# Reordering the recurrent units of a hybrid decoder trunk, with three of their chunks in three rounded passes

**Profiler page.** The page is one execution under the profiler, slowest core; times in us unless marked ns, Lnnn a source line. Parts: engine busy times, 40 slices in busy tenths (PEclk is TensorE's granted clock), DMA queues, the critical chain, the costliest instruction groups (busy, mean ns, idle before and its releaser), DMA issues.

```text
span 2041.9 us, 31711 instructions
## 1 busy us (share of the span) xinstructions
PE 2009.5 (98%) x12826; PEld 1658.8 (81%) x12826; DVE 1498.4 (73%) x1492; ACT 1175.0 (58%) x1067; POOL 54.2 (3%) x56
## 2 busy tenths in 40 slices
PE   8998999999999999999999999999999999999998
PEld 8888989999999978889987677777777777777775
DVE  4767565666645646754868898888988888888887
ACT  4536444433334427434557777677767767677775
POOL 0200010000000020011000000000000000000000
PEclk9999999999999989999999999999999999999999
DMA  7523224555554523223459999899989999999995
GB/s 306 180 92 122 104 104 147 181 186 186 186 186 154 185 100 137 86 90 115 170 186 369 372 356 368 328 368 370 358 342 355 367 364 363 343 354 369 361 366 196
DMA packets 70790, 503.93 MB, mean 247 GB/s; under 512 B 8320, under 2 KB 8576, under 8 KB 9984
## 3 DMA queue, kind: packets, MB, share of 16 engines
q1 hardware_dynamic: 69792, 499.03, 65.5%
q10 hardware_dynamic: 864, 2.95, 0.4%
HBM read 500.90 MB, written 1.05 MB: 246 GB/s over the span
## 4 chain that ended last, share of the span: by engine, by line
PE 58%; DVE 1%; ACT 0%; issue 0%; DVEq 0%
PE g L510 38%; PE m L510 19%; PE m L1233 1%; DVE ring_low L2161 0%; PE m L560 0%; PE m L796 0%; DVE arena L2069 0%; DVE h L2481 0%; PE g L995 0%; DVE rstd L2479 0%; PE m L1226 0%; DVE h L2183 0%; DVE rep L2186 0%; DVE arena L2051 0%; ACT L1341 0%
## 5 line engine op out<-in xcount | busy, mean ns | idle before, releaser
L2216 DVE TENSOR_TENSOR ring_low<-ring,we_high 128x2048 fp32r<-128x2048 f32 x336 | 765.2, 2289 | 122.4 <-ACT we_high L1618 121.8
L1618 ACT ACTIVATE we_high<-ring 128x2048 fp32r<-128x2048 f32 x334 | 640.8, 1919 | 269.8 <-PE g L510 170.0
L510 PE MATMUL g<-we_high,hg_high 128*96 128x512 f32 x896 | 355.8, 397 | 0.0
L510 PE MATMUL g<-ring_low,hg_high 128*96 128x512 f32 x896 | 353.0, 394 | 0.0
L510 PE MATMUL g<-we_high,hg_low 128*96 128x512 f32 x896 | 352.1, 393 | 0.0
L510 PE MATMUL g<-h_high,ring_low 128*128 128x256 f32 x1232 | 345.1, 282 | 0.0
L510 PEld LDWEIGHTS g<-h_high,ring_low 128*128 128x128 f32 x1232 | 231.3, 189 | 0.0
L510 PE MATMUL g<-h_low,w_high 128*128 128x256 f32 x720 | 200.4, 282 | 0.0
L510 PE MATMUL g<-h_high,w_high 128*128 128x256 f32 x720 | 200.2, 281 | 0.0
L510 PEld LDWEIGHTS g<-we_high,hg_low 128*96 128x96 f32 x896 | 144.3, 161 | 63.3
L510 PEld LDWEIGHTS g<-we_high,hg_high 128*96 128x96 f32 x896 | 144.7, 161 | 58.7
(11 more groups left out here) (328 smaller groups left out, 3160.4 us busy)
## 6 DMA issues: line engine op xcount, KB each, us to landing
ring<-stream SPq DMA_DIRECT2D x472, 1024.0 KB, 4.9
sw<-sw_in SPq DMA_DIRECT2D x1, 1088.0 KB, 11.0
sw<-sw_in ACTq DMA_DIRECT2D x1, 1088.0 KB, 9.1
x<-x_in SPq DMA_DIRECT2D x4, 256.0 KB, 4.2
out<-h ACTq DMA_DIRECT2D x4, 256.0 KB, 2.7
cc<-cc_in SPq DMA_DIRECT2D x1, 816.5 KB, 12.3
rep<-rep_in SPq DMA_DIRECT2D x1, 768.0 KB, 13.5
rep<-rep_in ACTq DMA_DIRECT2D x1, 768.0 KB, 8.1
```

The source lines that it names most:

```text
L510: return pe.matmul(o, a, b, start=start, stop=stop, skip_group_check=True)
L1618: A(we_high[n % 3][:, :], ring[:, slot, :], ACT.Copy).then_inc(high_ready, 1)
L2216: TT(ring_low[:, slot, :], ring[:, slot, :], we_high[n % 3][:, :], ALU.subtract).then_inc(low_ready, 1)
```

**Timings so far.**

- time, median of 3 (lowest, highest): 2040.57 us (2038.91, 2043.69)
- the profiled execution, its span: 2043.77 us, 2041.9 us
- granted clock over the span: 0.993
- PE busy: 2009.5 us (98%)
- DVE busy: 1498.4 us (73%)
- ACT busy: 1175.0 us (58%)
- one 128x2048 split: ACT copy, DVE subtraction: 1919 ns, 2289 ns
- chain that ended last, PE's share of the span: 58%

**Computes.**

```python
def mixer_rwkv7(zc, mix, w0, w2, a0, a2, g2, k_k, k_a, r_k, ln_g, ln_b):
    zc = zc + (token_shift(zc) - zc) * mix
    r, k, v, lw, la, lg = split_cols(zc, (512, 512, 512, 64, 64, 128))
    w_log = -softplus(-(w0 + tanh(lw) @ w2)) - 0.5
    decay = exp(-exp(w_log))
    a = sigmoid(a0 + la @ a2)
    g = sigmoid(lg) @ g2
    kk = k * k_k
    kk = kk / maximum(norm(kk, per head), 1e-12)
    k = k * (1.0 + (a - 1.0) * k_a)
    o = scan(rwkv7_step, s0, (r, decay, k, v, kk, kk * a))
    o = group_norm(o) * ln_g + ln_b + sum(r * k * r_k, per head) * v
    return o * g

branches = stack([y_a, y_b, y_c, y_d], axis=2)
proj = einsum('btkc,kcd->btkd', branches, w_branch)
merged = sum(sigmoid(z_g) * proj, axis=2)
x = x + merged @ w_out
```

**Patch.**

- The units of C are projected in the order 6, 2, 3, 0, 1, 4, 5 (low-rank inputs, keys, queries, values). The weight stream in memory keeps its order; the queue reads its chunks by a table for the mixers of both layers.
- Chunks 14, 15 and 18 of each layer are multiplied in three rounded passes, with their own high buffers; chunks 12, 13, 16 and 17 stay plain f32.
- The low-rank products for decay and rate, the decay's running sum and its exponentials, the scaled keys, their squares and the per-head sums are computed between chunks 15 and 18, where they stood behind chunk 18.
- Before the recurrence there are 11 quarters of the merge at the side, where there were 22; the following ones stand where they stood, and 11 more run after the recurrence.
- In D's rows, each quarter of chunk 14 stands ahead of its row, where it stood behind it.

```diff
--- before.py
+++ after.py
@@ -53,11 +53,13 @@
 FLOOR = 1e-24
 
 
+C_ORDER = [6, 2, 3, 0, 1, 4, 5]
 Z_UNITS = [("zg", 0), ("zg", 1), ("xbc", 0), ("xbc", 1), ("xbc", 2), ("xbc", 3), ("v", 0), ("v", 1), ("u", 0), ("u", 1),
-           ("b", 0), ("b", 1)] + [("c", i) for i in range(CT // 2)]
+           ("b", 0), ("b", 1)] + [("c", i) for i in C_ORDER]
 NZ = len(Z_UNITS)
 NS = 11
 N_SLOTS = 5
+SCAN_SPLIT = (14, 15, 18)
 HALF = 1024
 MERGE_ORDER = [0, 1, 3, 2]
 STEPS = 8
@@ -65,7 +67,7 @@
 
 MERGE_CHUNKS = [(_s, _u) for _s in range(STEPS - 2) for _u in range(3)] + [(6, 0), (6, 1), (7, 0), (7, 1), (6, 2), (7, 2)]
 
-SIDE = [("cw", 4), ("ss", 4), ("bo", 8), ("sr", 4), ("kt", 2)]
+SIDE = [("cg", 4), ("sr", 4), ("kt", 3)]
 for _c in range(2):
     SIDE += [(f"s1{_c}", 1), (f"s2{_c}", 1), (f"s3{_c}", 1)]
...
@@ -118,9 +120,9 @@
 
 M_USES = ([("norm1", 0), ("dt", 1), ("cb", 2), ("xt0", 3), ("xt1", 0), ("bt", 1), ("dtT", 2)]
           + [(f"row{i}", (3 + i) % 4) for i in range(4)]
-          + [("st", 3), ("yd0", 0), ("yd1", 1), ("a0", 2), ("a1", 3), ("dn", 0), ("b0", 1), ("b1", 2)]
-          + [("cw0", 3), ("cw1", 0), ("ca0", 1), ("ca1", 2), ("cg0", 3), ("cg1", 0), ("ss", 1),
-             ("bo0", 2), ("bo1", 3), ("vt0", 0), ("vt1", 1), ("sr0", 2), ("sr1", 3), ("kt", 0), ("nt", 1)])
+          + [("st", 3), ("yd0", 0), ("cw0", 1), ("ca0", 2), ("cw1", 3), ("ca1", 0), ("yd1", 1), ("a0", 2), ("a1", 3), ("dn", 0), ("b0", 1), ("b1", 2)]
+          + [("ss", 3), ("cg0", 0), ("cg1", 1), ("sr0", 2), ("sr1", 3), ("bo0", 0), ("bo1", 1),
+             ("vt0", 2), ("vt1", 3), ("kt", 0), ("nt", 1)])
 for _c in range(NCH):
     _r = 2 * _c + 1
     _r0 = _r + 1
...
@@ -284,8 +288,8 @@
         gg = tiles(11816, 4)
         oo = tiles(6144, 4)
         kept = small[:, 128:128 + L * CT].rearrange("p (l j) -> p l j", l=L)
-        w_log, c_sum, aa, kk = (tiles(20072 + i * 1024, 4) for i in range(4))
-        e_in, e_neg, e_ex = (tiles(7696 + i * 1024, 4) for i in range(3))
+        w_log, c_sum, aa, kk = (tiles(at, 4) for at in (26216, 27240, 9744, 23144))
+        e_in, e_neg, e_ex = (tiles(at, 4) for at in (7696, 8720, 22120))
         k2 = tiles(10792, 4)
         reset = area(8720, 1024)
...
@@ -483,7 +505,11 @@
                     sp.dma_start(early[:, :, :], counts[:, :, 0:EARLY]).then_inc(all_consts_in, 16)
                     sp.dma_start(rep[:, :], rep_in[0]).then_inc(layer_in, 16)
             turns = N_CHUNKS // RING
-            with sp.Fori(1, turns) as i:
+            mixers = (MIX1 + NZ + RING - 1) // RING
+            for n in range(RING, mixers * RING):
+                sp.wait_ge(chunks_used, n - RING + 1)
+                sp.dma_start(ring[:, n % RING, :], stream[placed(n)]).then_inc(landed[n % RING], 16)
+            with sp.Fori(mixers, turns) as i:
                 for s in range(RING):
 
                     sp.wait_ge(chunks_used, i * RING + (s - RING + 1))
...
@@ -646,21 +677,25 @@
                                             ident[0:H, 0:H])
                 fill(l, "dtT", last)
                 for i in range(4):
+                    project_quarter(l, 14, i)
                     m_free(pe, l, f"row{i}")
                     for j in range(2):
                         hd = 2 * i + j
                         last = mm(mb(f"row{i}")[:, j * T:(j + 1) * T], ident[0:H, hd:hd + 1].to_broadcast([H, P]), d_cs)
                     fill(l, f"row{i}", last)
-                    project_quarter(l, 14, i)
 
             def project_quarter(l, n, part):
 
                 unit, half = Z_UNITS[n], part // 2
                 if part == 0:
                     g_free(pe, l, unit)
-                w = chunk(chunk0(l) + n)
+                if part == 0:
+                    pe.wait_ge(scan_low_ready, scan_chunk(l, n))
+                low = ring_low[:, (chunk0(l) + n) % RING, :].rearrange("p (b m) -> p b m", b=BLK)
+                high = scan_w(n).rearrange("p (b m) -> p b m", b=BLK)
                 for k in range(4 * (part % 2), 4 * (part % 2) + 4):
-                    last = mm(gb(unit)[:, half * T:(half + 1) * T], w[:, DT * half + k, :], h[:, k, :], k == 0, k == DT - 1)
+                    last = three(gb(unit)[:, half * T:(half + 1) * T], high[:, DT * half + k, :], low[:, DT * half + k, :],
+                                 h_high[:, k, :], h_low[k // 4][:, k % 4, :], k == 0, k == DT - 1)
                 if part == 3:
                     last.then_inc(chunks_used, 1)
@@ -708,41 +743,41 @@
                 pe.wait_ge(S["pooled"], l + 1)
                 two_banks(l, "b", lambda j: sw[:, SW["pool"] + j * P:SW["pool"] + (j + 1) * P], lambda j: yB[:, j, :])
 
+            def low_rank(l, name, i):
+
+                rows, bank = (slice(0, 64) if name == "cw" else slice(64, P)), mb(f"{name}{i}")
+                for j in range(2):
+                    at = SW["w2a2"] + (2 * i + j) * P
+                    last = mm(bank[:, j * T:(j + 1) * T], sw[rows, at:at + P], zc[rows, 12, 1:T + 1])
+                fill(l, f"{name}{i}", last)
+
+            def mixer_c_decay(l):
+                pe.wait_ge(S["lora_ready"], 2 * (l + 1))
+                for name, i in (("cw", 0), ("ca", 0), ("cw", 1)):
+                    m_free(pe, l, f"{name}{i}")
+                    low_rank(l, name, i)
+
+            def mixer_c_rate(l):
+                m_free(pe, l, "ca1")
+                low_rank(l, "ca", 1)
+
             def mixer_c(l):
                 def side(point):
 
                     merge_quarters(l, *SIDE_AT[point])
 
-                side("cw")
-                pe.wait_ge(S["lora_ready"], 2 * (l + 1))
-                w2 = sw[0:64, SW["w2a2"]:SW["w2a2"] + 512]
-                a2 = sw[64:P, SW["w2a2"]:SW["w2a2"] + 512]
-                for i in range(2):
-                    m_free(pe, l, f"cw{i}")
-                    m_free(pe, l, f"ca{i}")
-                    for j in range(2):
-                        tc, mc = slice(j * T, (j + 1) * T), slice((2 * i + j) * P, (2 * i + j + 1) * P)
-                        last = mm(mb(f"cw{i}")[:, tc], w2[:, mc], zc[0:64, 12, 1:T + 1])
-                        if j:
-                            fill(l, f"cw{i}", last)
-                        last = mm(mb(f"ca{i}")[:, tc], a2[:, mc], zc[64:P, 12, 1:T + 1])
-                        if j:
-                            fill(l, f"ca{i}", last)
                 two_banks(l, "cg", lambda j: sw[:, SW["g2"] + j * P:SW["g2"] + (j + 1) * P], lambda j: zc[:, 13, 1:T + 1])
-                side("ss")
-                pe.wait_ge(S["krsq"], l + 1)
-                pe.wait_ge(S["by_head_ready"], 1)
-                head_sums(l, "ss", tmp1)
-                side("bo")
-                pe.wait_ge(S["rk_ready"], l + 1)
-                two_banks(l, "bo", lambda j: heads, lambda j: tmp2[:, j, :])
-
-                for c in range(NCH):
-                    turn(l, f"vt{c}", [zc[:, 8 + j, 1 + c * P:1 + (c + 1) * P] for j in range(4)])
-                side("sr")
+                side("cg")
                 pe.wait_ge(S["spread_ready"], l + 1)
                 pe.wait_ge(S["sr_ready"], l + 1)
                 over_heads(l, "sr")
+                side("sr")
+                pe.wait_ge(S["rk_ready"], l + 1)
+                two_banks(l, "bo", lambda j: heads, lambda j: tmp2[:, j, :])
+                for i in range(CT // 2):
+                    g_done(pe, l, ("c", i))
+                for c in range(NCH):
+                    turn(l, f"vt{c}", [zc[:, 8 + j, 1 + c * P:1 + (c + 1) * P] for j in range(4)])
                 side("kt")
                 pe.wait_ge(S["ab_ready"], l + 1)
                 turn(l, "kt", [ka[:, j, 0:P] for j in range(4)])
@@ -1287,12 +1322,17 @@
                 project(l, 15, 16)
                 mixer_d_states(l)
                 mixer_d_out(l, 0)
+                mixer_c_decay(l)
                 project(l, 16, 17)
+                mixer_c_rate(l)
                 mixer_d_out(l, 1)
                 mixer_a(l)
                 project(l, 17, 18)
                 mixer_d_norm(l)
                 mixer_b(l)
+                pe.wait_ge(S["krsq"], l + 1)
+                pe.wait_ge(S["by_head_ready"], 1)
+                head_sums(l, "ss", tmp1)
                 project(l, 18, NZ)
                 mixer_c(l)
                 merge(l)
@@ -1373,6 +1413,13 @@
                         continue
                     q.add(ins, g_drained[G_PLAN[unit][0]])
 
+            def scan_high(l, n):
+
+                c = chunk0(l) + n
+                act.wait_ge(landed[c % RING], 16 * (c // RING + 1))
+                act.wait_ge(chunks_used, c - 3 if n > 14 else chunk0(l))
+                A(scan_w(n), ring[:, c % RING, :], ACT.Copy).then_inc(scan_high_ready, 1)
+
             def mixer_d_dt(l):
...
@@ -1400,10 +1460,21 @@
                 drain(l, "st", A(st[:, :, :], mb("st")[:, :].rearrange("p (g n) -> p g n", g=2), ACT.Copy))
                 act.wait_ge(S["seg_ready"], NCH * l + 2)
                 q.add(A(mT[:, :, :], seg[:, :, :], ACT.Exp), S["seg_exp"])
```

(147 more changed lines are left out.)

**Estimate beforehand.** The prediction took TensorE, busy for 98% of the span, to bound the kernel. Passes, waits, clock and new waits summed as -5.5 - 10.5 - 3 + 2.5 = -16.5 us, so 2024 us, 2015 to 2034 us 8 times in 10.

**Outcome.** New time over old: 0.9872, so faster.

The changed kernel took 2014.95 us (median of 4 executions, 2014.51 to 2015.15) against 2040.69 us for the kernel before beside it: a ratio of 0.9872, 95% interval 0.9855 to 0.9889, so 25.7 us less. The forecast was 2024 us.

The account below looks back on a forecast made before the run.

Parts of the forecast that it names:

- Moving decay, keys and key norms beside chunks 14 to 18: In both layers, TensorE's waits for low-rank sigmoids, bonus product and normalized keys were to vanish: 10.5 us less.
- The quarters of the merge taken from that place and run after the recurrence: The 11 quarters of the merge moved behind the recurrence were to cost the same there.
- Three passes for six chunks: Chunks 14, 15 and 18 of each layer were to take 0.9 us less each, six times: 5.5 us less.
- New waits and the row order: Extra splits on VectorE and ScalarE, and D's last row without its following quarter: 1 to 1.5 us a layer, 2.5 us more.
- the scaled states and the first masked block may come late: After D's last row, no longer followed by a quarter of chunk 14; counted within 2.5 us of new waits.
- The clock: Dips to 0.51 and 0.64 of full speed after TensorE's waits should go: 2.5 to 3.5 us less, 3 in the sum.

**Why the prediction was right in its direction and wrong in its size.**

The change made the kernel 25.7 us faster (2040.69 to 2014.95 us); the forecast was 16.5 us, 2024 us, with a range down to 2015 us, and the time fell just below it. The main cause of the gain is that TensorE no longer waits for branch C's preparation: with the reordered units and the moved preparation alone the kernel took 2027.9 us, 14.6 us less. Step by step:

**Moving decay, keys and key norms beside chunks 14 to 18: right, and the main cause.** The forecast said that TensorE's waits behind chunk 18, 5.3 us a layer, and the two falls of the clock after them would go, 13.5 us in all. With the move alone, the three chunks in plain f32 and D's rows ahead of their quarters as before, the gain was 14.6 us (9.2 to 19.6 us). Its trace shows 11.5 us less of waits, of which the forecast ones are 10.4 us, and the two falls gone, 3.4 us. The quarters of the merge taken from that place and run after the recurrence left no cost that shows beside these two terms, as said.

**Three passes for six chunks: right, a little small.** Forecast 5.5 us. The starts of the chunks in the traces give 6.4 us, and the changed kernel put back to plain f32 took 2022.86 us, with a span 6.1 us longer at nearly the same clock. What the forecast did not see is that the passes gave 2.3 us (-0.2 to 4.9 us) when they were put into the kernel before by themselves. Their high buffers lie over buffers of the merge, ScalarE stood 2.1 us in layer 0 and 3.1 us in layer 1 before it could fill those, and the low-rank sigmoid behind it came late: a new wait of 1.7 and 2.6 us on TensorE, 1.9 us more of waits in all. The remaining loss went with a lower clock, a mean of 0.993 or less in eight of ten executions. In the changed kernel the sigmoid stands ahead of those copies.

**New waits and the row order: wrong, in sign. This is the step that failed.** D's rows are four small products of branch D; the diff puts a quarter of chunk 14 ahead of each, where it stood behind. The forecast took 2.5 us for new waits, from the extra splits on VectorE and ScalarE and because D's last row is no longer followed by a quarter: "the scaled states and the first masked block may come late". Neither came late. The one new wait is for the reciprocal of the key norms, 0.5 us a layer, and it is absent when the chunks are in plain f32, so it belongs to the splits. The row order did the opposite of what was feared: it filled a wait that stood in the trace before and that the forecast did not count, 1.0 us in each layer, TensorE ahead of the first row for the bank that VectorE was still emptying. Net of all, the waits fell by 12.1 us where 8.0 us had been forecast. Putting just the moved line into the kernel before made it 5.3 us faster (2.9 to 8.0 us), though only 2.1 us against those of its executions with a mean clock of 0.996 or more. In the moved kernel in plain f32 it was worth 5.0 us and in the changed kernel 4.6 us, by medians of four executions each.

**The clock: right in kind, too small.** The forecast gave the clock 3 us, for two short falls behind the waits that it meant to remove, and they did go: 3.4 us. In layer 1 of the profiled execution of the kernel before there was a longer one, after the 1.0 us wait ahead of the rows: quarters of 3.8 us for 1.99 us, 6.6 us in all. Of the profiled executions that had this wait, three of four (the kernel before, the passes by themselves, the move by itself) show such a fall within 2 us of it in layer 1; of the four without it (the row order by itself, the change in plain f32, the changed kernel twice) none does. The fourth with the wait, the changed kernel with its rows put back ahead of their quarters, had none in layer 1, and in layer 0, where the same wait stands, only one of the four had one. So by these runs a fall in that place goes with the wait but is not forced by it. Over 18 executions of the kernel before on one chip, ten had the lower mean clock (0.992 to 0.995) and took 2041.6 us or more; on the other chip it was one of seven. The long fall is therefore in the medians only in part. The Trainium skill, in "TensorE: Matmul & The Clock Gate", Part 1, says that the array's clock is throttled by default and that activity releases it, and that the same kernel's count of slow matmuls differs from run to run; the executions here agree, with 2037.8 to 2046.6 us for one program.

Together: of the 9.2 us by which the forecast was short, the waits are 4.1 us (12.1 for 8.0) and the passes 0.9 us (6.4 for 5.5), both as the traces have them. That leaves about 7 us of the 25.7 us for the clock, where 3 us had been given. The runs give the same total in other steps, 14.6 us for the move, 5.0 us for the row order and about 6.5 us for the passes, but each is measured on top of the one before, so that they had to add up. What stays open is the clock's part in the row order. Of its 5 us, 2.0 us are waits in every trace. The other 3 us would be fewer falls, by the mean clocks of the executions; but with the rows put back in the changed kernel the falls in the trace lay behind layer 1's merge and at the choice of experts (6.8 us, against 1.7 and 8.5 us in the two traces of the changed kernel), where the diff changes nothing.

**What to carry to other kernels.**

A wait of 1 us on an engine that is otherwise 98% busy can be worth more than 1 us when the clock falls after it, as it did here in four of eight cases: list all of its waits in the stretch that a diff touches, the short ones too, and ask of each line of the diff which it fills. When an item of filler moves from behind a dependent step to ahead of it, look first at what stands idle ahead of that step. And ask what a new buffer holds up: the same three passes gave 2.3 us where ScalarE's copies had to wait for the buffers ahead of work that TensorE needed next, and about 6.5 us where that work stood ahead of the copies.

**What was not expected of the hardware.**

- A wait of 1.01 us was followed by 13 us or so at half clock, longer than the 3 us stretches that followed waits of 2.1 and 2.3 us in the same kernel. TensorE had work throughout, plain f32 quarters and rows of 8 partitions; with the same work and each quarter moved ahead of its row, without the wait, it stayed at full clock. The plain f32 is not the reason: with the quarters in three passes and the wait in its place, the fall in layer 1 lasted 17 us. Why it lasted so long in that place was not tested.
- The clock also fell behind layer 1's merge and at the choice of experts, in some executions longer than in others, and one execution of the changed kernel took 6 us more than the others by them (2021.19 us against 2014.7 to 2015.2 us). One profiled execution is thus no measure of a gain of 5 us: the two compared here differed by 28.8 us, the medians by 25.7 us.
- A 128x256 product in three rounded passes takes 0.36 us and in plain f32 0.42 us, from start to start over a chunk of 16 (5.79 and 6.72 us).
